# Sixteen-bit one-hot tiles with a contiguous pair, and recurrence matmuls grouped by tile shape

## The diff under test

The tokens' rows, columns and gates, and the index row they are compared with, become 16-bit tiles in which every value stands twice, so that the innermost axis of all operands is a contiguous pair. To make room, a tile of ones and some parameter columns move. The zero matmuls that opened and closed the sums of the down pass go; the first and last matmul of each sum carry the start and stop flags instead. In the recurrences the matmuls of 128 rows are made once for two chunks and stand ahead of those of 64 rows. The diff, cut:

```diff
@@ Peer.__init__ @@
-        self.rowT, self.colT = small(T), small(T)
-        self.gateT = fold(small(T, 3), "t q", q=3)
-
-        self.zero = small(T)
+        self.rowT = fold(small(T, 2), "t c", c=2)
+        self.colT = fold(small(T, 2), "t c", c=2)
+        self.gateT = fold(small(T, 3, 2), "t q c", q=3, c=2)
...
+        self.iota1 = k.sb("iota1", [P, P], BF16)
@@ Peer.onehots @@
-        j = self.iota[:, phase * HALF_J:(phase + 1) * HALF_J]
-        dve.tensor_tensor(self.hot[:, :, :], spread(j, 1, GROUP), spread(self.colT[:, at], 2, HALF_J), ALU.is_equal).then_inc(self.hot_ready, 1)
-        dve.tensor_tensor(self.left[:, g, :, :], spread(self.iota, 1, GROUP), spread(self.rowT[:, at], 2, P), ALU.is_equal)
+        pairs = lambda x: x.rearrange("p (a c) -> p a c", c=2)
+        j = pairs(self.iota1[:, phase * HALF_J:(phase + 1) * HALF_J])
+        hot = self.hot.rearrange("p t (a c) -> p t a c", c=2)
+        dve.tensor_tensor(hot, spread(j, 1, GROUP), spread(self.colT[:, at, :], 2, HALF_J // 2), ALU.is_equal).then_inc(self.hot_ready, 1)
+        left = self.left[:, g, :, :].rearrange("p t (a c) -> p t a c", c=2)
+        dve.tensor_tensor(left, spread(pairs(self.iota1[:, :]), 1, GROUP), spread(self.rowT[:, at, :], 2, P // 2), ALU.is_equal)
         dve.wait_ge(self.hot_ready, r * STEPS + (phase * HALF_J + n + 1))
-        dve.tensor_tensor(self.right[:, g, :, :, :], spread(self.hot[:, :, :], 2, 3), spread(self.gateT[:, at, :], 3, HALF_J),
-                          ALU.mult).then_inc(self.ready, 1)
+        right = self.right[:, g, :, :, :].rearrange("p t q (a c) -> p t q a c", c=2)
+        dve.tensor_tensor(right, spread(hot, 2, 3), spread(self.gateT[:, at, :, :], 3, HALF_J // 2), ALU.mult).then_inc(self.ready, 1)
@@ Peer.tensor @@
-        self.zeros(pe, True)
-        with pe.Fori(0, ROUNDS) as r:
+        for n in range(STEPS):
+            self.dense_gates(pe, 2 * ROUNDS, n)
+            self.down_column(pe, 2 * ROUNDS, n // PAIR, n % PAIR, first=n == 0)
+        with pe.Fori(1, ROUNDS) as r:
...
-        self.zeros(pe, False).then_inc(self.summed, 1)
+        for n in range(STEPS):
+            self.down_column(pe, 4 * ROUNDS - 1, n // PAIR, n % PAIR, last=n == STEPS - 1)
@@ recurrences @@
+                if c % 2 == 0:
+                    for h in range(4):
+                        pe.matmul(k.bank[(4, 7)[h % 2]][:, (h // 2) * P:(h // 2) * P + P], b["AT"][:, unit(m, h, 4), :],
+                                  b["gv"][:, m, h * P:h * P + P], start=(h < 2), stop=False, skip_group_check=True)
                 for h in range(4):
-                    o = k.bank[(4, 7)[h % 2]][r, (h // 2) * P:(h // 2) * P + P]
-                    pe.matmul(o, b["gqi"][rows(h), h // 2, t], b["S"][rows(h), h // 2, :],
-                              start=True, stop=False)
-                    mm = pe.matmul(o, b["AT"][:, unit(m, h, 4), r], b["gv"][:, m, h * P:h * P + P],
-                                   start=False, stop=True)
+                    mm = pe.matmul(k.bank[(4, 7)[h % 2]][r, (h // 2) * P:(h // 2) * P + P], b["gqi"][rows(h), h // 2, t],
+                                   b["S"][rows(h), h // 2, :], start=False, stop=(h >= 2), skip_group_check=True)
                 mm.then_inc(outs, 1)
...
+                if c % 2 == 0:
+                    for h in range(8):
+                        pe.matmul(half(2, 6, h), b["MrkT"][:, unit(m, h, 8), :], b["v"][:, m, h * 64:h * 64 + 64],
+                                  start=(h < 2), stop=False, skip_group_check=True)
                 for h in range(8):
-                    o = half(2, 6, h)[r, :]
-                    pe.matmul(o, b["rt"][rows(h), h // 2, t], b["Z"][rows(h), h // 2, :], start=(h < 2), stop=False, skip_group_check=True)
-                    pe.matmul(o, b["MrkT"][:, unit(m, h, 8), r], b["v"][:, m, h * 64:h * 64 + 64], start=False, stop=False,
+                    pe.matmul(half(2, 6, h)[r, :], b["rt"][rows(h), h // 2, t], b["Z"][rows(h), h // 2, :], start=False, stop=False,
                               skip_group_check=True)
```

More of the change, by code:

```diff
@@ L135 @@
 MASK, MASK_AT = masks()
-COLS = [("norm_w", 16), ("ada_b", 48), ("final_w", 8), ("mix_g", 16), ("mix_b", 16), ("ffn_g", 16),
-        ("ffn_b", 16), ("mu_rkv", 12), ("w0", 4), ("a0", 4), ("k_k", 4), ("k_a", 4), ("r_k", 4),
-        ("gla_a_b", 2), ("a_bs", 8), ("cond", 16)]
+COLS = [("mix_g", 16), ("mix_b", 16), ("ffn_g", 16), ("ffn_b", 16), ("mu_rkv", 12), ("w0", 4), ("a0", 4), ("k_k", 4),
+        ("k_a", 4), ("r_k", 4), ("gla_a_b", 2), ("norm_w", 16), ("ada_b", 48), ("final_w", 8), ("a_bs", 8), ("cond", 16)]
 COL_AT, _o = {}, 0
@@ L145 @@
 NCOLS = _o
+COLS2 = COL_AT["norm_w"][0]
 ROWS = [("a_ln_w", 512), ("a_ln_b", 512), ("subln_w", 128), ("lq1", 64), ("lq2", 64), ("lk1", 64), ("lk2", 64),
@@ L185, in __init__ @@
         self.ident = self.sb("ident", [P, P])
-        self.ones = self.sb("ones", [P, P])
-        self.cols = self.sb("cols", [P, NCOLS])
+        self.cols = self.sb("cols", [P, COLS2])
         self.ring = [self.sb(f"ring{s}", [P, SLOT]) for s in range(SLOTS)]
@@ L232, in col @@
         o = COL_AT[name][0] + i
-        return self.cols[:, o:o + n]
+        return self.cols[:, o:o + n] if o < COLS2 else self.cols1[:, o - COLS2:o - COLS2 + n]
     def feed(self, sync, count):
@@ L503, in setup @@
     k.h = k.sb("residual", [P, KC, TC])
+    k.ones = k.sb("ones", [P, P])
+    k.cols1 = k.sb("cols1", [P, NCOLS - COLS2])
     loaded = k.sem("setup_loaded")
@@ L509, in _ @@
         def _(sync):
-            sync.dma_start(k.cols[:, :], d["cols"]).then_inc(loaded, 16)
+            sync.dma_start(k.cols[:, :], d["cols"][:, 0:COLS2]).then_inc(loaded, 16)
+            sync.dma_start(k.cols1[:, :], d["cols"][:, COLS2:NCOLS]).then_inc(loaded, 16)
             k.feed(sync, 0)
@@ L520, in _ @@
             act.dma_start(k.h[:, :, T:TC], d["ctxT"].rearrange("(k p) t -> p k t", p=P)).then_inc(loaded, 16)
-            act.wait_ge(loaded, 80)
+            act.wait_ge(loaded, 96)
 def modulation(k):
@@ L1742, in _ @@
                 pool.memset(b[name][:, :, :], 0.0).then_inc(filled, 1)
+            k.pool.step(pool.memset(k.ones, 1.0))
+            k.pool.settle(pool)
         @block.scalar
@@ L2318 @@
 GROUP = 4
-SMALL = 17 * T
+SMALL = 21 * T
 QUART = PART // P
@@ L2337, with __init__ @@
 class Peer:
-    def __init__(self, k, layer, hidden, qT, keys, iota, iota16):
-        self.k, self.layer, self.hidden, self.qT, self.keys, self.iota, self.iota16 = k, layer, hidden, qT, keys, iota, iota16
+    def __init__(self, k, layer, hidden, qT, keys, iota):
+        self.k, self.layer, self.hidden, self.qT, self.keys = k, layer, hidden, qT, keys
         self.o = HALF_J * T
@@ L2362, in __init__ @@
         self.gate = self.scratch(256).rearrange("p (m i n) -> p m i n", m=2, i=P_H)
-        self.rest = self.scratch(256)
+        self.rest = self.scratch(2 * T).rearrange("p (t c) -> p t c", c=2)
+        self.iota = iota
+        self.iota1 = k.sb("iota1", [P, P], BF16)
         at = 0
@@ L2384, in __init__ @@
         self.scored, self.copied, self.shifted, self.exped, self.picked, self.turned, self.ready, self.dense, self.applied, \
-            self.stored, self.hh_ready, self.hl_ready, self.hot_ready, self.summed = (k.sem(f"peer_{n}{layer}") for n in (
+            self.stored, self.hh_ready, self.hl_ready, self.hot_ready = (k.sem(f"peer_{n}{layer}") for n in (
                 "scored", "scores_copied", "shifted", "exped", "picked", "picks_turned", "onehots_ready", "gates_dense",
-                "gates_applied", "up_stored", "hidden_hi_ready", "hidden_lo_ready", "column_onehots", "down_summed"))
+                "gates_applied", "up_stored", "hidden_hi_ready", "hidden_lo_ready", "column_onehots"))
     def scratch(self, n):
         self.o += n
-        assert self.o <= P_N * T
+        assert self.o <= P_N * T - P
         return self.hidden[:, self.o - n:self.o]
@@ L2452, in up_column, with down_column @@
             mm.then_inc(k.consumed, 1)
-    def down_column(self, pe, r, s, j):
+    def down_column(self, pe, r, s, j, first=False, last=False):
         k = self.k
@@ L2466, in down_column @@
                 out = k.bank[cc // 2][:, (cc % 2) * T:(cc % 2) * T + T]
-                for a, b in ((k.hi, self.hh), (k.hi, self.hl), (k.lo, self.hh)):
-                    mm = pe.matmul(out, a[q][:, w], b[:, j, :], start=False, stop=False, skip_group_check=True)
+                for n, (a, b) in enumerate(((k.hi, self.hh), (k.hi, self.hl), (k.lo, self.hh))):
+                    mm = pe.matmul(out, a[q][:, w], b[:, j, :], start=first and cc % 2 == 0 and n == 0,
+                                   stop=last and cc % 2 == 1 and n == 2, skip_group_check=True)
             mm.then_inc(k.consumed, 1)
@@ L2492, in turn_picks @@
         mm.then_inc(self.turned, 1)
[L2494 to L2500, removed]
     def tensor(self, pe):
@@ L2523, in tensor @@
                 self.down_column(pe, r + 2 * ROUNDS, n // PAIR, n % PAIR)
```

(35 more changed lines are left out.)

## What the kernel has to compute

```python
def rwkv7_scan(r, w, k, v, a, b):            # one of two recurrences of the layer
    def step(S, inp):
        r_t, w_t, k_t, v_t, a_t, b_t = inp
        sa = jnp.einsum('bhij,bhj->bhi', S, a_t)
        S = S * w_t[:, :, None, :] + sa[..., None] * b_t[:, :, None, :] + v_t[..., None] * k_t[:, :, None, :]
        return S, jnp.einsum('bhij,bhj->bhi', S, r_t)
    ...

def gla_chunked(q, k, v, log_a):             # the other one, in chunks of 64 tokens
    ...
    o = jnp.einsum('bhnij,bhnje->bhnie', A, v)
    ...
    o = o + jnp.einsum('bhnid,bhnde->bhnie', q_in, S_prev)
    ...

def peer_ffn(x, w_q, sub_keys, exp_u, exp_v):
    q = (x @ w_q).reshape(B, T, PEER_HEADS, 2, PEER_DKEY // 2)
    s = jnp.einsum('bthcd,hcnd->bthcn', q, sub_keys).astype(F32_2)
    top_s, top_i = lax.top_k(s, PEER_TOPK)
    ...                                      # 8 heads x 16 picks out of 128 x 128 experts per token
    gate = jax.nn.softmax(best_s, axis=-1)
    def block(args):
        xb, ib, gb = args
        h = jax.nn.gelu(jnp.einsum('md,mkd->mk', xb, exp_u[ib]).astype(F32_2), approximate=False)
        coef = (gb * h).astype(xb.dtype)
        return jnp.einsum('mk,mkd->md', coef, exp_v[ib])
```

## The kernel as it stood

| | before |
|---|---|
| median of 3 runs | 3005.89 us (3000.68 to 3006.42) |
| profiled execution | 2999.36 us, span 2997.6 us |
| TensorE (PE) busy | 2594.2 us, 87% |
| TensorE weight loads (PEld) busy | 2419.3 us, 81% |
| VectorE (DVE) busy | 1988.2 us, 66% |
| ScalarE (ACT) busy | 1347.4 us, 45% |
| GpSimd (POOL) busy | 643.0 us, 21% |

### Profiler output for the unedited kernel

The page is one execution under the profiler, slowest core; times in us unless marked ns, Lnnn a source line. Parts: engine busy times, 40 slices in busy tenths (PEclk is TensorE's granted clock), DMA queues, the critical chain, the costliest instruction groups (busy, mean ns, idle before and its releaser), DMA issues. The chain is left out here.

```text
span 2997.6 us, 61808 instructions
## 1 busy us (share of the span) xinstructions
PE 2594.2 (87%) x22240; PEld 2419.3 (81%) x22240; DVE 1988.2 (66%) x4119; ACT 1347.4 (45%) x2439; POOL 643.0 (21%) x506
## 2 busy tenths in 40 slices
PE   5798677798399589999999999866899999999998
PEld 2598556468397588999988899865899999988997
DVE  5501632341652469599999966546596899999765
ACT  5632334234320265655544455523555555444554
POOL 0144124227200379100000000162593000000000
PEclk9899779799696799999999999987999999999999
DMA  9522012115100234544434355421344544443452
GB/s 302 179 91 79 1 39 75 59 57 156 42 1 1 72 132 163 180 157 155 161 141 146 140 180 184 136 89 36 128 168 168 169 154 154 145 148 141 171 193 98
DMA packets 153851, 374.20 MB, mean 125 GB/s; under 512 B 8656, under 2 KB 102880, under 8 KB 137088
## 3 DMA queue, kind: packets, MB, share of 16 engines
q1 hardware_dynamic: 150784, 367.59, 36.1%
q10 hardware_dynamic: 2944, 4.98, 0.5%
HBM read 371.49 MB, written 1.05 MB: 124 GB/s over the span
## 5 line engine op out<-in xcount | busy, mean ns | idle before, releaser
L2413 ACT ACTIVATE w_hi<-ring 128x512 fp32r<-128x512 f32 x1024 | 643.6, 631 | 779.7 <-PE bank L2468 417.4
L2419 DVE TENSOR_TENSOR w_lo<-ring,w_hi 128x512 fp32r<-128x512 f32 x864 | 572.2, 690 | 207.7 <-ACT w_hi L2413 194.7
L360 POOL TENSOR_TENSOR w_lo<-ring,w_hi 128x512 fp32r<-128x512 f32 (+2 forms) x264 | 328.5, 1258 | 1340.4 <-ACT w_hi L351 1328.8
L2450 PE MATMUL bank<-x_hi,w_hi 128*128 128x256 f32 x2048 | 591.8, 289 | 20.4 <-POOL w_lo L2419 19.7
L2468 PE MATMUL bank<-hidden_hi,w_hi 128*128 128x256 f32 x2048 | 579.4, 283 | 34.3 <-issue 21.4
L2450 PE MATMUL bank<-x_lo,w_hi 128*128 128x256 f32 x2048 | 579.2, 283 | 0.0
L2450 PE MATMUL bank<-x_hi,w_lo 128*128 128x256 f32 x2048 | 578.9, 283 | 0.0
L2468 PE MATMUL bank<-hidden_hi,w_lo 128*128 128x256 f32 x2048 | 569.7, 278 | 0.0
L2468 PE MATMUL bank<-hidden_lo,w_hi 128*128 128x256 f32 x2048 | 569.2, 278 | 0.0
L2468 PEld LDWEIGHTS bank<-hidden_hi,w_hi 128*128 128x128 f32 x2048 | 383.8, 187 | 45.9 <-issue 29.9
L2450 PEld LDWEIGHTS bank<-x_hi,w_hi 128*128 128x128 f32 x2048 | 392.8, 192 | 24.2 <-ACT w_hi L2413 18.0
(11 more groups left out here) (519 smaller groups left out, 4460.8 us busy)
## 6 DMA issues: line engine op xcount, KB each, us to landing
ring<-in_peer_uT SPq DMA_DIRECT2D x128, 1024.0 KB, 4.9
ring<-in_peer_v SPq DMA_DIRECT2D x128, 1024.0 KB, 4.8
ring<-in_even_w_in SPq DMA_DIRECT2D x26, 1024.0 KB, 5.2
ring<-in_ada_w SPq DMA_DIRECT2D x24, 1024.0 KB, 8.8
ring<-in_odd_w_in SPq DMA_DIRECT2D x12, 1024.0 KB, 5.3
ring<-in_even_w_out SPq DMA_DIRECT2D x8, 1024.0 KB, 5.1
ring<-in_odd_w_out SPq DMA_DIRECT2D x8, 1024.0 KB, 5.1
ring<-in_peer_w_q SPq DMA_DIRECT2D x8, 1024.0 KB, 5.4
```

Of the source, the lines that this page charges most:

```text
L360: eng.tensor_tensor(k.lo[g % PARTS][:, 0:n], src, k.hi[g % PARTS][:, 0:n].bitcast(F32), ALU.subtract).then_inc(k.lo_ready, 1)
L2413: act.activation(k.hi[q][:, :], k.ring[slot][:, q * PART:q * PART + PART], ACT.Copy).then_inc(k.hi_ready, 1)
L2419: eng.tensor_tensor(k.lo[q][:, :], k.ring[slot][:, q * PART:q * PART + PART], k.hi[q][:, :].bitcast(F32), ALU.subtract).then_inc(k.lo_read ...
L2450: mm = pe.matmul(k.bank[s][:, j * T:j * T + T], a[q][:, w], b[:, cc, :], start=(cc == 0 and n == 0), stop=(cc == KC - 1 and n == 2))
```

## On the chip

The edit saved 2.7% of the run time.

The changed kernel takes 2926.01 us (median of 4 runs, 2922.07 to 2926.97), the kernel before 3006.15 us: a ratio of 0.9734, 95% interval 0.9717 to 0.9751, or 80.1 us less. The two profiled spans are 73.1 us apart, 2997.6 and 2924.5 us, since the times of the kernel before fall in two groups, near 3000 and near 3006 us, and its profiled run (2999.36 us) is of the lower one.

A forecast was written before the change was run, and what follows sets the result against it. The prediction took VectorE to bound the gated down steps and TensorE the gated up steps, with the recurrence also mattering. Savings of 51, 24 and 4 us sum to 79 us, giving 2927 us, range 2902 to 2960.

The forecast's parts named there:

- VectorE bounds the gated down step, and its three one-hot operations fall from 1.81 to about 1.0 us: Expert layers' gated down pass: contiguous 16-bit pairs let VectorE take two elements at a time; its step falls from 3.67 to 2.85 us.
- The gated up pass gains nothing, as TensorE already sets its step: Expert layers' gated up pass: TensorE is full at 3.31 us a step, so less VectorE work saves nothing.
- TensorE then bounds the gated down step at 3.25 us, 51 us in all: Gated down pass of both expert layers: TensorE becomes the bound at 3.25 us, saving 0.40 us in each of 128 steps.
- The recurrence saves 24 us: Recurrence: grouping matmuls by tile shape and making full-width products once for two chunks saves 28 us, of which 24 is counted.
- one that I put at 3.2 us: Recurrence, even chunk: the first alternating stretch, 6.50 us before, was estimated at 3.2 us once grouped by shape.
- The 4 us that I kept back: Recurrence: 24 us counted of 28, because shorter matmuls would hide less of VectorE's and ScalarE's work.
- Zero-fill matmuls, about 4 us: Sums of the down pass: dropping the zero-fill matmuls and their waits saves about 4 us.

## Looking back

### Why the prediction was right in its total, and which of its steps missed

**The main cause.** The kernel became faster by 80.1 us, 3006.15 to 2926.01 us, for two reasons. With the contiguous pair alone undone (16-bit values, one element repeated) the changed kernel took 2970.3 us, so the pair brings 44 us: VectorE's one-hot work in a gated down step fell from 1.81 to 1.00 us. With the old order of the recurrences alone put back it took 2957.9 us, so grouping the matmuls by shape brings 32 us. The predicted 2927 us was met within a microsecond, which was partly luck. In the profiles the gated down stages gave 7 us less than predicted and the recurrence 11 us more, an unchanged stage lost 13, the work ahead of the recurrence gained 4, and the profiled run of before lay 7 us below its median.

**VectorE bounds the gated down step, and its three one-hot operations fall from 1.81 to about 1.0 us: right.** They take 1.00 us after. The dtype alone did nothing: with all operands 16-bit and one element repeated along the innermost axis they took 1.80 us, and the gated down stage 231.6 us in place of 209.2. The Trainium skill, "VectorE: DVE Perf Modes", section "Mode 2×_1P — pack two bf16 into one 32-bit read", asks for a 16-bit dtype and a step of one, among other things; the trace agrees, the 768-element product taking 0.55 us with the pair and 0.94 us without.

**The gated up pass gains nothing, as TensorE already sets its step: right.** The stage took 212.4 us before and 212.3 after, with VectorE's busy time falling from 50.0 to 40.0 us in 50.

**TensorE then bounds the gated down step at 3.25 us, 51 us in all: the term was mis-sized.** The step is 3.32 us (209.2 us over 63 intervals), and the stages gave 43.7 us. I took a pace between a dense stretch of before and the up pass; the change also moved the hidden tiles against the weight tiles, and the down pass fell to the pace of the up pass. With the tiles put back 64 bytes the stages took 206.0 and 206.1 us, 49.9 us less than before, so nearly all of the miss is the tiles' place.

**The recurrence saves 24 us: mis-sized too.** The stage went from 79.8 to 44.5 us, 35.3. The mechanism was right: with the matmuls grouped by shape but their number unchanged the stage still took 47.1 us. In an alternating stretch each change of shape, with the two passes behind it, took 0.40 us at a granted clock of 0.5 (1.2 GHz) and 0.26 us at 1.0 (2.4 GHz). What I left out was the clock: I sized the grouped stretches from sixteen passes in 0.93 us, a row at a clock of 0.5, and one that I put at 3.2 us took about 2.5. Before, the clock was at 0.5 for most of the stage (mean 0.60); after, it rose to 1.0 in the first chunk and stayed there through the other three (mean 0.82). It went with the order of the matmuls in other runs as well: 0.64 with the old order put back, 0.84 with grouping alone. An estimate from the two prices and the two means, with the time at 0.5 shortened by 0.26 / 0.40: at the higher clock throughout, the stage would have taken about 57 us before and 39 us after, so about half of the 35 us is the order itself and half the clock that rose with it. The 4 us that I kept back for less hidden work were not needed: TensorE was idle in the stage for 6.3 us before and 6.8 after. The Trainium skill, "TensorEngine Tiling (Array Packing)", section "Key Properties", says that changing the tiling mode drains TensorE; the trace agrees: in one of the two alternating stretches it shows a wait of 0.33 us (at a clock of 0.5) ahead of nearly every new shape. In the other it shows the long steps without a recorded wait.

**Zero-fill matmuls, about 4 us: near.** The joint ahead of each down pass fell from 2.7 to 2.3 us, and the part behind each down pass became 0.9 us shorter: 2.6 us in all, with other work in those parts too.

**Not foreseen: the ungated down pass became slower.** In the profiles it went from 184.2 and 177.3 us to 187.1 and 187.2, a loss of 12.8 us, though no work there was changed. The place of the hidden tiles explains 6.8 us: with 64 unused bytes ahead of them the stages took 183.8 and 183.7 us. The rest comes from one fast stretch before, 6.9 us shorter than the other layer's with all tiles at the same addresses, and its cause stays open. Another 4.0 us were gained ahead of the recurrence and not traced further.

### What to carry to other kernels

When a VectorE operand repeats one value along the innermost axis, storing it twice as 16-bit values and walking in contiguous pairs can take the operation to little over half its time (0.94 to 0.55 us here); count the gain only in the stages where VectorE sets the step, down to the next engine's bound. Group small matmuls by tile shape, and price an alternating chain at the clock that the granted clock shows, since the grouped order raised it here as well (mean 0.60 to 0.82). When tiles are added or removed, compare the pace of matmuls in stages that the change doesn't touch: a streamed tile that moved by 64 bytes against the others changed it by 2% here.

### What the runs showed that was not expected

TensorE's pace depended on how far its streamed tile lies from the tiles ahead of it, among them those that its weights are loaded from. In the changed kernel, ungated down steps in 50 us held 419 matmuls with the streamed and the weight tile a multiple of 128 bytes apart, and 427 with 64 bytes more; moving both together changed nothing (419). The whole kernel differed by 13.2 us of 2926. The kernel before held 427 in its first layer, and 424 with its tile moved onto a multiple of 128, so this distance is not the whole account. Two distances modulo 128 were compared; other moduli were not separated. The Trainium skill, "TensorE: Matmul & The Clock Gate", section "Step-by-step: what each phase is for", holds that loading the next weights takes no read bandwidth from the running matmul. No run here shows whether that read is what the place disturbs: the unsplit hidden values moved with the streamed tile, and the weight ring kept its distance from the weight tiles. By which mechanism, and against which tile, the place acts stays open.
